# Ring of 18 weight slots, pooling weights by layer, and ten small products before the first chunk

## The edit

The ring gets 18 places. To make room, tiles that were live at separate times share places (`nT`, `sq`, `ue`, `fold`, `own_turn`, `turn_cos`, `bias_parts`), and `poolw` holds one layer: layer 0's half is loaded behind chunk 8, layer 1's behind chunk 40. Because of the new places, `own_turn` (two ScalarE moves) and `fold` (two VectorE additions) are now filled in layer 1 and not at the start. Between the transposes of x and the first chunk TensorE gets ten products of 128x128.

```diff
+BRIDGE = 10
...
-SLOTS = 16
+SLOTS = 18
...
-        own_turn = tile("own_turn", [P, TURN])
-        poolw = tile("poolw", [P, DEPTH, N_GROUPS, P])
-
-        bias_parts = tile("bias_parts", [P, BANK], F32R)
+        poolw = tile("poolw", [P, N_GROUPS, P])
+
         ones = tile("ones", [P, P])
-        fold = tile("fold", [P, P])
...
-        nT = tile("nT", [P, KT, P])
...
-        turn_cos = tile("turn_cos", [P, BANK], at=probsT_at)
-        turn_sin = tile("turn_sin", [P, BANK], at=probsT_at + 4 * BANK)
+        bias_parts = tile("bias_parts", [P, BANK], F32R, at=probsT_at)
+        turn_cos = tile("turn_cos", [P, BANK // 2], at=probsT_at + 4 * BANK)
+        turn_sin = tile("turn_sin", [P, BANK // 2], at=probsT_at + 6 * BANK)
...
+        ue = tile("ue", [P, 2 * P], at=gate_at + 4 * BANK)
+        sq_0, sq2_0, sq_1 = [tile(n, [P, D_MODEL], at=at) for n, at in (
+            ("sq_0", q_at), ("sq2_0", gate_at), ("sq_1", gate_at + 4 * D_MODEL))]
+
+        through = w_hi_at + 4 * SLOT * ((len(SPLIT) - 3) % HI_SLOTS)
+        nT_0 = tile("nT_0", [P, KT, P], at=gate_at + 4 * D_MODEL)
+        nT_1 = tile("nT_1", [P, KT, P], at=through)
+        fold = tile("fold", [P, P], at=through + 4 * D_MODEL)
+        own_turn = tile("own_turn", [P, TURN], at=gate_at)
...
                 if n == 8:
-                    sp.dma_start(poolw[:], pool_w).then_inc(poolw_in, 16)
+                    sp.dma_start(poolw[:], pool_w[:, 0]).then_inc(poolw_in, 16)
+                if n == 40:
+
+                    sp.wait_ge(S[0]["y_done"], 1)
+                    sp.dma_start(poolw[:], pool_w[:, 1]).then_inc(poolw_in, 16)
...
@@ scalar, layer 0
-                    for h in range(2):
-                        mm = move(own_turn[h * HALF:(h + 1) * HALF], con[0:HALF, C_ROPE:C_ROPE + TURN])
-                    mm.then_inc(own_turn_ready, 1)
@@ scalar, layer 1, ahead of move_kv()
+                    for h in range(2):
+                        mm = move(own_turn[h * HALF:(h + 1) * HALF], con[0:HALF, C_ROPE:C_ROPE + TURN])
+                    mm.then_inc(own_turn_ready, 1)
...
@@ tensor, behind turn_x
+            for _ in range(BRIDGE):
+                nc.tensor.matmul(psum[:, B_ROOT, 0:P], ones[:], ones[:], start=True, stop=True)
+
...
@@ vector, from the start to layer 1, ahead of normalise(0)
-            for h in range(2):
-                mm = nc.vector.tensor_tensor(fold[:, h * HALF:(h + 1) * HALF], ident[:, 0:HALF], ident[:, HALF:P],
-                                             ALU.add)
-            mm.then_inc(fold_ready, 1)
+                    for h in range(2):
+                        mm = nc.vector.tensor_tensor(fold[:, h * HALF:(h + 1) * HALF], ident[:, 0:HALF],
+                                                     ident[:, HALF:P], ALU.add)
+                    mm.then_inc(fold_ready, 1)
```

More of the change, by code:

```diff
@@ L183, in trunk @@
         ring_lo = [tile(f"ring_lo{i}", [P, SLOT], F32R, at=ring_at + 4 * SLOT * i) for i in range(SLOTS)]
+        w_hi_at = end[0]
         w_hi = tile("w_hi", [P, HI_SLOTS, SLOT], F32R)
@@ L203, in trunk @@
         diag = tile("diag", [P, P])
-        root_rows = tile("root_rows", [P, P])
-        nT = tile("nT", [P, KT, P])
         n_hi_at = end[0]
@@ L218, in trunk @@
         u = tile("u", [P, POOL_WIDTH])
-        ue = tile("ue", [P, 2 * P])
         k_rot = tile("k_rot", [P, 2, 3 * HEAD_DIM])
+        root_rows = tile("root_rows", [P, P])
         q_at = end[0]
@@ L266, in trunk @@
         xe = tile("xe", [HALF, D_MODEL], at=gate_at)
-        sq = tile("sq", [P, D_MODEL], at=gate_at + 4 * D_MODEL)
+        ue = tile("ue", [P, 2 * P], at=gate_at + 4 * BANK)
[6 more added lines that the diff above has]
+        own_turn = tile("own_turn", [P, TURN], at=gate_at)
         eT = tile("eT", [P, KT, HALF], at=y_lo_at)
@@ L271, in trunk @@
         h_lo = tile("h_lo", [P, HT, P], F32R, at=mixer_at + 4 * D_FF)
-        assert mixer_at + 8 * D_FF <= probsT_at
+        assert mixer_at + 8 * D_FF <= end[0]
         hT = tile("hT", [P, HT // 2, P], at=mixer_at)
@@ L400, in _ @@
                 ffn = STRIPS0 if l == 0 else STRIPS1
+                sq, sq2, nT = (sq_0, sq2_0, nT_0) if l == 0 else (sq_1, sq_1, nT_1)
                 def squares(h):
@@ L496, in squares2 @@
                     src = x[:, h * BANK:(h + 1) * BANK] if l == 0 else xf[:]
-                    nc.scalar.activation(sq[:, h * BANK:(h + 1) * BANK], src, ACT.Square).then_inc(s["squared2"], 1)
+                    nc.scalar.activation(sq2[:, h * BANK:(h + 1) * BANK], src, ACT.Square).then_inc(s["squared2"], 1)
                 def root2():
@@ L601, in _ @@
                 act.wait_ge(products, LAST + h + 1)
-                nc.scalar.activation(sq[:, half], psum[:, B_SUM[h], 0:BANK // 2], ACT.Square, accum_out=ss[:, h:h + 1]
+                nc.scalar.activation(sq_1[:, half], psum[:, B_SUM[h], 0:BANK // 2], ACT.Square, accum_out=ss[:, h:h + 1]
                                      ).then_inc(s["squared2"], 1)
@@ L697, in _ @@
                 windows = (1, 0) if l == 0 else (0,)
+                nT = (nT_0, nT_1)[l]
                 def normed(k):
@@ L794, in pool_groups @@
                     pe.wait_ge(s["pooled"], 1)
-                    pe.wait_ge(poolw_in, 16)
+                    pe.wait_ge(poolw_in, 16 * (l + 1))
                     for g in range(N_GROUPS):
-                        mm = nc.tensor.matmul(psum[:, B_Y, g * own:(g + 1) * own], poolw[:, l, g, :],
+                        mm = nc.tensor.matmul(psum[:, B_Y, g * own:(g + 1) * own], poolw[:, g, :],
                                               pooledT[:, g, 0:own], start=True, stop=True)
@@ L1198, in _ @@
                 nc.vector.memset(pool_edge[:, g, :], 0.5 / (1 << g))
-            nc.vector.memset(ue[0:HALF], 0.0)
             nc.vector.memset(pool_main[own_rows, :, rows_before], 0.0).then_inc(band_step, 1)
             dve.wait_ge(ident_ready, 1)
-            for h in range(2):
-                mm = nc.vector.tensor_tensor(fold[:, h * HALF:(h + 1) * HALF], ident[:, 0:HALF], ident[:, HALF:P],
-                                             ALU.add)
-            mm.then_inc(fold_ready, 1)
             dve.wait_ge(x_in, 16)
@@ L1280, in _ @@
                     nc.vector.reciprocal(inve[0:HALF], mse[0:HALF]).then_inc(e_inverse, 1)
+                    nc.vector.memset(ue[0:HALF], 0.0)
                 dve.wait_ge(s["rooted"], l + 1)
@@ L1413, in sum_x2 @@
                         dve.wait_ge(s["squared2"], h + 1)
-                        row_sum(ss[:, h:h + 1], sq[:, h * BANK:(h + 1) * BANK]).then_inc(s["summed2"], 1)
+                        row_sum(ss[:, h:h + 1], sq2[:, h * BANK:(h + 1) * BANK]).then_inc(s["summed2"], 1)
                     dve.wait_ge(s["summed2"], 2)
```

## The computation

```python
for l in range(2):
    h = rmsnorm(x, norm_mix[l])
    proj = h @ w_in[l]                                  # 1024 -> 1280: u, q, k, v
    a = multiscale_pool(u, pool_w[l], pool_scale[l]) @ w_branch_pool[l]
    b = swa_sink_attention(rope(q), rope(k), v, sinks[l]) @ w_branch_attn[l]
    g_a, g_b = split(sigmoid(h @ w_gate[l] + b_gate[l]))    # 1024 -> 2048
    x = x + (g_a * a + g_b * b) @ w_out[l]
    h2 = rmsnorm(x, norm_ffn[l])
    x = x + (silu(h2 @ w_ffn_gate[l]) * (h2 @ w_ffn_up[l])) @ w_ffn_down[l]   # 2816 wide
return rmsnorm(x, norm_final)
```

## The kernel as it stood

| | before |
|---|---|
| median of 3 runs | 353.87 us |
| time of the profiled execution | 352.75 us |
| its span, slowest core (core 7) | 351.0 us |
| spans of all cores | 348.0 to 351.0 us |
| PE busy | 333.9 us (95%) |
| DVE busy, ACT busy | 159.4 us (45%), 146.0 us (42%) |
| stream's queue (q1) | 114.90 MB, 96.7% of 16 engines' span |
| mean rate of all transfers | 328 GB/s |
| chain that ended last, shares | PE 81%, DMA 13%, DVE 3%, ACT 2% |
| wait of SyncE's queue for PE's line L680, core 4 | 2.4 us in 5 waits, longest 1.1 us |
| mean granted clock, core 7 | 0.883 |

### Its profile

How to read it: one execution, slowest core, us unless ns; L and a number is a source line. 1 busy time by engine, 2 the same in 40 slices (tenths; PEclk the granted TensorE clock), 3 DMA queues, 4 the chain that set the end, 5 groups by cost and what they waited for, 6 DMA issues and landing times.

```text
span 351.0 us, 3814 instructions; the slowest of 8 cores (348.0 to 351.0 us)
## 1 busy us (share of the span) xinstructions
PE 333.9 (95%) x1535; PEld 208.7 (59%) x1535; DVE 159.4 (45%) x182; ACT 146.0 (42%) x168; POOL 26.7 (8%) x61
## 2 busy tenths in 40 slices
PE   7699999999999999999999999999989999999775
PEld 6263378777675888888988886534323333345443
DVE  3322836969968778868877764003020200000001
ACT  3314467766683866766766634114110220111001
POOL 1683020300000000000000000400000000000000
PEclk9898899999888888888888889889987988889999
DMA  7999999999999999999999999999999999999992
GB/s 188 314 350 331 347 343 331 329 345 342 334 336 351 336 340 340 329 355 334 338 340 347 334 339 323 356 351 332 347 340 335 353 338 329 324 318 345 340 340 93
DMA packets 9646, 115.27 MB, mean 328 GB/s; under 512 B 1094, under 2 KB 1350, under 8 KB 2076
## 3 DMA queue, kind: packets, MB, share of 16 engines
q1 hardware_dynamic: 9452, 114.90, 96.7%
q10 hardware_dynamic: 176, 0.13, 0.1%
HBM read 114.76 MB, written 0.26 MB: 328 GB/s over the span
## 4 chain that ended last, share of the span: by engine, by line
PE 81%; DMA 13%; DVE 3%; ACT 2%; issue 1%; SPq 0%; DVEq 0%; ACTq 0%
PE psum L680 20%; PE psum L646 13%; DMA ring<-stream 13%; PE psum L647 12%; PE psum L648 12%; PE psum L669 8%; PE psum L637 3%; PE psum L627 3%; PE psum L738 1%; PE psum L741 1%; DVE ring_lo L1227 1%; ACT w_hi L384 1%; PE psum L1036 1%; PE psum L814 1%; PE psum L872 1%
## 5 line engine op out<-in xcount | busy, mean ns | idle before, releaser
L1227 DVE TENSOR_TENSOR ring_lo<-ring,w_hi 128x2048 fp32r<-128x2048 f32 x47 | 107.6, 2289 | 41.1 <-ACT w_hi L384 40.9
L384 ACT ACTIVATE w_hi<-ring 128x2048 fp32r<-128x2048 f32 x47 | 89.6, 1914 | 43.0 <-PE psum L648 36.5
L680 PE MATMUL psum<-ring,nT 128*64 128x512 f32 (+2 forms) x288 | 64.5, 601 | 0.2 <-DVE nT L1492 0.2
L646 PE MATMUL psum<-w_hi,n_lo 128*128 128x512 f32 (+1 forms) x120 | 50.2, 419 | 0.0
L648 PE MATMUL psum<-w_hi,n_hi 128*128 128x512 f32 (+1 forms) x120 | 48.6, 405 | 0.0
L647 PE MATMUL psum<-ring_lo,n_hi 128*128 128x512 f32 (+1 forms) x120 | 48.6, 405 | 0.0
L680 PEld LDWEIGHTS psum<-ring,nT 128*64 128x64 f32 x288 | 21.3, 148 | 36.5 <-issue 34.7
L669 PE MATMUL psum<-ring,nT 128*128 128x512 f32 (+1 forms) x64 | 29.0, 611 | 3.5 <-DMA ring<-stream 3.5
L646 PEld LDWEIGHTS psum<-w_hi,n_lo 128*128 128x128 f32 x120 | 25.3, 211 | 5.8 <-issue 1.7
L648 PEld LDWEIGHTS psum<-w_hi,n_hi 128*128 128x128 f32 x120 | 25.3, 211 | 4.6
L647 PEld LDWEIGHTS psum<-ring_lo,n_hi 128*128 128x128 f32 x120 | 25.3, 211 | 4.4 <-issue 0.3
(11 more groups left out here) (211 smaller groups left out, 336.8 us busy)
## 6 DMA issues: line engine op xcount, KB each, us to landing
ring<-stream SPq DMA_DIRECT2D x45, 2048.0 KB, 12.4
ring<-stream SPq DMA_DIRECT2D x9, 1024.0 KB, 12.6
ring<-stream SPq DMA_DIRECT2D x3, 1536.0 KB, 9.4
ring<-stream SPq DMA_DIRECT2D x2, 1792.0 KB, 10.7
x<-x_main SPq DMA_DIRECT2D x1, 668.0 KB, 6.0
poolw<-pool_w SPq DMA_DIRECT2D x1, 512.0 KB, 14.1
ring<-stream SPq DMA_DIRECT2D x1, 512.0 KB, 10.8
ring<-stream SPq DMA_DIRECT2D x2, 256.0 KB, 6.5
```

The source lines that it names most:

```text
L384: return nc.scalar.activation(dst, src, ACT.Copy, scale=scale)
L646: nc.tensor.matmul(out, lhs_lo[:, k, :], hi, start=start, stop=False)
L680: mm = nc.tensor.matmul(psum[h * HALF:(h + 1) * HALF, bank, 0:width], lhs(k), w[:, 2 * i + h, :], start=k == k_first, stop=k == k_last)
L1227: nc.vector.tensor_tensor(ring_lo[n % SLOTS][:, 0:WIDTHS[n]], place(n), w_hi[:, j % HI_SLOTS, 0:WIDTHS[n]].bitcast(F32), ALU.subtract).the ...
```

## Timing with the edit

Run time stayed within half a per cent, up by 0.29%.

| | before | after |
|---|---|---|
| median of 22 runs each | 353.90 us (352.71 to 355.63) | 354.99 us (353.98 to 356.62) |
| ratio | | 1.0029, 95% interval 1.0016 to 1.0041 |
| profiled execution, its span | 352.75 us, 351.0 us | 356.62 us, 354.9 us |
| spans of the cores | 348.0 to 351.0 us | 349.0 to 354.9 us |
| stream's queue | 9452 packets, 114.90 MB | 9596 packets, 114.90 MB |

The change costs 1.09 us by the medians: small, but the interval of the ratio does not reach 1.

A forecast was written before the change was run, and what follows sets the result against it. The prediction took the kernel to be bound by its weight stream; the ring's small gain, with 0 us for products, halves and moved steps, made 353.87 less 0.3 us, about 353.6 us, range 352.4 to 354.6.

The forecast's parts named there:

- The stream sets the end, and TensorE does not.: Whole kernel: the weight stream, engines 0.96 to 1.00 busy at 327 to 341 GB/s, sets the end; TensorE has slack there.
- Two more slots give 0 to 0.5 us: Weight ring: waits for a free place are short and covered by another 2 MB load; gain at most 2.4 us, counted 0 to 0.5.
- the 0.3 us that the sum took off: Total over all terms: 353.87 less 0.3 us gives about 353.6 us.
- The 0.5 us read for core 7: Stream's queue: total wait for TensorE's products was 0.5 us, 0.2 us at most at a time.
- The ten products give 0 us.: Before the first chunk: they lift the clock and start layer 1 earlier, but move neither first nor last transfer: 0 us.
- Pooling weights in two halves are the same bytes, so 0 us.: Pooling weight load on the stream: splitting it moves the same bytes, so it costs 0 us.
- The moved steps of layer 1 cost nothing.: Layer 1: two turn-table moves on ScalarE delay TensorE about a microsecond at most, while it has landed chunks stored: 0 us.
- The strongest way to slower: Rearranged tiles delay layer 1 or disturb the stream by 0.4% of 340 us, giving 355.2 us; slower by over 0.3%: 0.08.
- The way to faster: At a lower clock the full ring starves the engines; two slots then give 352.4 us; faster by over 0.3%: 0.20.

## Review

### Why the prediction missed

The main cause of the measured 1.1 us is the load of the pooling weights. Cut in two, it reads 2 KB out of every 4 KB row of memory, and the stream, which sets the end on most cores, runs slower while these pieces pass through it. Around the first half the eight cores' mean rate fell from 338 to 306 GB/s for 5.5 us, around the second from 348 to 323 GB/s. In time that is 5.5 us x (1 - 306/338) = 0.5 us and 5.5 us x (1 - 323/348) = 0.4 us, together 0.9 us of the 1.1 us measured, as an estimate from one profile of each kernel. The halved load alone, put into the kernel before, took 354.91 us against 354.00. The whole change with one unbroken load took 353.76 against 354.00 us (that kernel used layer 1's pooling weights in both layers), and the whole change with the weights stored by layer, so that the halves have no gaps, 351.76 against 351.63 us, both on another chip. No single one of these three intervals settles it. Together they do: the three kernels that read the weights in halves with gaps lie at 1.0018 to 1.0029, the three that do not at 0.9997 to 1.0006; weighted by their intervals, an estimate, that is 1.0026 (1.0016 to 1.0036) against 1.0000 (0.9988 to 1.0013). The dips of the rate come and go with the gaps. And the mean over the eight cores' spans rose by 0.68 us with the halved load alone, with an interval of 0.17 to 1.16 us. With the unbroken load it rose by 0.43 us and without gaps by 0.39 us, with intervals that reach 0; both of these kernels have the ten products, which alone went with 0.24 us.

Point by point:

- *The stream sets the end, and TensorE does not.* Right in the main. The transfer engines' share stayed at 0.99 to 1.01, and a loss on the stream's side of less than a microsecond came back nearly in full. But TensorE has its part where its granted clock is low: in the profile after, the core with 0.78 at the end needed 9.0 us from the last landing to its end, the core with 0.98 8.1 us, and on the core that ended last TensorE did not wait in its last 14 us of products.
- *Two more slots give 0 to 0.5 us, since the queue hardly waits for a place, and another load is in flight while it does.* Right in the mechanism, and no gain shows. The waits for TensorE on core 4 fell from 2.8 us to 0.4 us, and with 18 slots and a whole load the ratio was 1.0006 (0.9984 to 1.0029), which does not exclude the 0.3 us that the sum took off. The 0.5 us read for core 7 left out a second line of such waits there, 0.3 us in one wait; nothing hangs on it.
- *The ten products give 0 us.* Right, as far as it shows: the kernel before with them alone took 353.95 us against 353.84 (ratio 0.9999, 0.9979 to 1.0018), and the whole change without them 354.68 against 353.84. That they lift the clock can't be read off one pair of profiles; over all runs low clocks were more frequent with them, as the last section says.
- *Pooling weights in two halves are the same bytes, so 0 us.* **This is the step that failed.** The bytes are the same, the rows are not. The step looked at 512 KB of 114.90 MB and took time to go with bytes. In the trace after, 256 packets of 2 KB took 1.95 us of the 16 engines where 128 packets of 4 KB had taken 1.48 us. Of these 0.47 us only 0.07 us is the shorter row (84 ns for most packets of 2 KB, 159 ns for most of 4 KB); 0.40 us is a larger share of packets that took much longer. The packets around them slowed too: the median of the stream's 16 KB packets in the 5.5 us around the first half was 708 ns, against 639 ns before. With a queue that is full for 96.7% of the span there is no slack for it to vanish in.
- *The moved steps of layer 1 cost nothing.* Nothing was seen of them: they are all in the kernel with 18 slots and the whole load, which shows no loss beyond its interval.
- *The strongest way to slower, 355.2 us by a disturbance of 0.4% of the stream.* The size was near the measured 354.99 us, and the stream it was, but by luck: the disturbance was put down to rearranged tiles, and no row was behind it; with a price on the changed load it would have been the likeliest case and not a chance of 0.08.
- *The way to faster, 352.4 us, where a low clock lets the ring starve the engines.* It did not show. In the kernel after, the 10 runs with a core below a mean clock of 0.92 took 355.33 us on average, the other 12 354.92.

The Trainium skill, page "DMA: Bandwidth & Descriptors", section "Specifications", gives 512 bytes as the least transfer for line rate. By that line, an estimate, the 2 KB rows would have cost nothing. Most packets of the trace nearly agree at 2 KB, with 84 ns against half of 159 ns at 4 KB, but not at 512 bytes, with 27 ns or 54 ns for each KB. The mean differs, and the measurement decides: in the halves with gaps, 2 KB took 125 ns on average of three kernels, which for 16 engines is 2048 x 16 / 125 ns = 262 GB/s, against 4096 x 16 / 185 ns = 354 GB/s for the whole rows. The same page, section "Latency and other measured facts", advises to lay tiles out contiguously in memory, there for row pitches at large powers of two, measured from 512 KiB to 8 MiB; here it paid at a pitch of 4 KB.

What stays open: why halves with gaps bring more long packets, which no run here took apart. Gaps alone do not do it: with the weights in eight loads of 512-byte rows, all passing within about 5 us, the long packets were 0.29 us of the sum, hardly more than with whole rows, and that kernel's 354.92 against 354.00 us (ratio 1.0026, 1.0001 to 1.0051) goes beyond the 0.3 us of its own dip. Without gaps the halves' packets still took 1.66 us against 1.48 and about a third of the first dip was left, and the ratio's interval (0.9974 to 1.0019) allows a few tenths of a microsecond. That kernel was profiled once, on another chip. The cost of a load in the middle of the stream, apart from its gaps, was not timed alone; the kernel without gaps has one there and shows no dip.

### What to carry to other kernels

Where one stream of transfers is busy from end to end, price every transfer that shares its engines by how it reads, not by its bytes: a tile cut in two to save room should also be stored in two, so that each piece is one unbroken stretch of memory. A deeper ring buys nothing when the queue's waits for a free place are short and another load covers them; look at the waits on the issuing queue before making room. And when the expected difference is a third of a per cent, compare rates in the stretch that was touched, because the spans of two single executions can differ three times as much as the kernels do. Look also at how the packets' times spread and not only at their mean: it was the mean that made packets of 512 bytes and of 2 KB look alike here.

### What the runs showed of the hardware

- The commonest time of a packet was the same in every kernel: 27 ns for 512 bytes, 84 ns for 2 KB, 159 ns for 4 KB, 309 ns for 8 KB and 611 ns for 16 KB. From these, an estimate: about 37.7 ns for each KB and 8 ns for each packet, so a packet of 512 bytes is about 40% dearer by the byte than one of 16 KB.
- On average packets took longer, and the loads in halves with gaps most of all: 125 ns for 2 KB, about 63 ns for each KB, against 46 ns in whole 4 KB rows and 52 ns in halves without gaps.
- The granted clock differs from core to core and from one execution to the next. After the change, cores 4 and 6 of the same die had 1.00 and 0.81 in the same stretch (window, busy times, granted clock, share, GB/s); core 4 first:

```profile
100.00:150.00 50.00, 50.00 (x215) 38.65 (x214) 44.15 (x32) 35.40 (x28) 0.00 (x0) 1.00 1.00 334
```

```profile
100.00:150.00 50.00, 49.52 (x181) 37.57 (x180) 37.21 (x29) 32.39 (x25) 0.00 (x0) 0.81 1.00 339
```

- The time follows the clock, though loosely. In the profile before all cores had mean clocks of 0.867 to 0.908 and ended at 348.0 to 351.0 us. In the profile after, cores 6 and 7 with 0.865 and 0.866 ended at 354.9 and 354.5 us, the others with 0.945 to 0.990 by 352.2 us. In the runs of the kernel before that went with the experiments, cores with a mean clock below 0.96 ended 1.0 to 1.5 us later on average than the others of the same chip (on the first chip 351.2 us for 64 records of a core against 349.7 us for 104). That is as much as the whole change costs. No run changed the clock alone, so this is seen and not shown as a cause.
- A mean clock below 0.92 was rare in the kernel before in those runs (6 of 536 records of a core), though its first profile had it on all eight cores. With the ten products it was more frequent: 12 of 88 records where they were alone, 26 of 176 in the kernel after, and 0 of 96 with the products taken out of it. With the products alone the ratio was still 0.9999 (0.9979 to 1.0018). Whether they bring the lower clock was not tested further.
